# Padding the operands of linears to another offset from the weights

## What was changed

A `Split` can be given a pad: an unused tile of so many bytes per partition, allocated before its two halves. The hidden tiles of the FFNs, `memn`, `mem_o`, `sc_in` and `px` get 64 bytes, `mixed` gets 128; the FFN behind a PLE gets none, as it lies behind the pad of `px`, and so does `ple_xn`. All that is allocated behind a pad within the scope moves with it. No instruction is added or taken away.

```diff
 class Split:
-    def __init__(self, k, name, tiles, stack=None, width=T):
+    def __init__(self, k, name, tiles, stack=None, width=T, pad=0):
+        if pad:
+            k.sb(name + "_pad", [P, pad // 4], F32, stack)
         self.hi = k.sb(name + "_hi", [P, tiles, width], F32R, stack)
         self.lo = k.sb(name + "_lo", [P, tiles, width], F32R, stack)
...
-    def ffn(self, name, then, post_gain=None):
+    def ffn(self, name, then, post_gain=None, pad=64):
         with ExitStack() as scope:
-            hid = Split(self, name + "_hidden", FT, scope)
+            hid = Split(self, name + "_hidden", FT, scope, pad=pad)
...
-            mem.x = Split(self, "memn", KT, scope)
+            mem.x = Split(self, "memn", KT, scope, pad=64)
...
-            m.mixed = mixed = Split(self, "mixed", KT, late)
+            m.mixed = mixed = Split(self, "mixed", KT, late, pad=128)
...
-            m.o = Split(self, "mem_o", KT, scope)
+            m.o = Split(self, "mem_o", KT, scope, pad=64)
...
-            yain = Split(self, f"m2{L}_sc_in", KT, inner)
+            yain = Split(self, f"m2{L}_sc_in", KT, inner, pad=64)
...
-        s.px = Split(self, f"ple{L}_px", 2, scope)
+        s.px = Split(self, f"ple{L}_px", 2, scope, pad=64)
         s.xn = Split(self, f"ple{L}_xn", KT, scope)
...
-                self.ffn(f"g2{i}", self.pre_norm(self.h, self.h_tok, f"ple_norm_2{i}", s.xn))
+                self.ffn(f"g2{i}", self.pre_norm(self.h, self.h_tok, f"ple_norm_2{i}", s.xn), pad=0)
```

## What the kernel has to compute

```python
def swiglu(x, w_gate, w_up, w_down):
    return (jax.nn.silu(x @ w_gate) * (x @ w_up)) @ w_down

def memory_cross_attention(h, m, w_q, w_kv, w_o): ...

def second_block(...):
    for i in range(DEPTH_2):
        h = h + 0.5 * swiglu_2(rmsnorm(h, ffn1_norm[i]), ffn1_wg[i], ffn1_wu[i], ffn1_wd[i])
        h = h + hybrid_mixer_2(rmsnorm(h, mix_norm[i]), ...)
        h = h + 0.5 * swiglu_2(rmsnorm(h, ffn2_norm[i]), ffn2_wg[i], ffn2_wu[i], ffn2_wd[i])
        gate = jax.nn.sigmoid(rmsnorm(h, ple_norm[i]) @ ple_w_gate[i])
        h = h + gate * (p[i] @ ple_w_proj[i])
```

## Where the time went without the edit

| what | value |
|---|---|
| median of 3 runs | 2411.43 us |
| profiled execution, its time | 2415.11 us |
| its span | 2413.3 us |
| mean granted TensorE clock | 0.971 |
| TensorE matmul busy | 2276.0 us (94%), 18686 matmuls |
| VectorE, ScalarE busy | 1547.9 us (64%), 1217.5 us (50%) |
| chain that ended last | TensorE 76%, of it 67% matmuls into `acc` |
| idle of TensorE on `acc` matmuls behind the `w_lo` split | 49.6 us |
| matmuls (three of each weight tile) on `xn` | 10944 |
| on the hidden tiles of `f1` and `f2`, of the four others | 1056, 2112 |
| on `sc_in`, `ple_xn`, `mixed`, `mem_o`, `px` | 384, 384, 192, 192, 96 |
| on `memn`, moving 256 columns, and as the loaded side | 192, 96 |

### Profiler output for the unedited kernel

One profiled execution on the slowest core, in us unless ns is written; L12 is line 12 of the kernel. 1 busy time (PEld: TensorE's weight loads), 2 busy tenths in 40 slices (PEclk: granted clock), 3 DMA queues, 4 the chain that ended last, 5 costly groups with the idle time before them and its releaser, 6 DMA issues.

```text
span 2413.3 us, 42670 instructions
## 1 busy us (share of the span) xinstructions
PE 2276.0 (94%) x18686; PEld 2228.1 (92%) x18686; DVE 1547.9 (64%) x2036; ACT 1217.5 (50%) x1626; POOL 6.0 (0%) x12
## 2 busy tenths in 40 slices
PE   7998899888999999998999999999999999999997
PEld 7998888788999899998898999999999989999997
DVE  5655675465664765577767666566557776667655
ACT  5444544355444544554766544454445466645443
POOL 0000000000000000000000000000000000000000
PEclk9998899998999999999999999999999999999998
DMA  7654331243655465455444656556545544455652
GB/s 212 194 180 140 106 104 62 73 146 98 188 187 184 140 201 186 145 168 156 124 131 160 190 182 191 173 152 202 190 157 158 162 134 126 147 190 176 198 187 84
DMA packets 261674, 379.23 MB, mean 157 GB/s; under 512 B 11536, under 2 KB 146704, under 8 KB 261360
## 3 DMA queue, kind: packets, MB, share of 16 engines
q1 hardware_dynamic: 260880, 373.69, 49.6%
q0 software_dynamic: 608, 2.82, 0.4%
HBM read 375.42 MB, written 1.05 MB: 156 GB/s over the span
## 4 chain that ended last, share of the span: by engine, by line
PE 76%; DVE 14%; ACT 7%; issue 2%; DMA 1%; ACTq 0%; SPq 0%; DVEq 0%
PE acc L1015 67%; PE small L1015 8%; DVE w_lo L1429 5%; ACT w_hi L2097 2%; DVE m_x L1517 1%; ACT squares L2118 1%; DVE squares L1449 1%; ACT xn_hi L2110 1%; DVE m_bc L1517 1%; DVE m_conv_out L1517 1%; DVE m_conv_in L1845 0%; DMA w_raw<-w_in_dram 0%; ACT m_x L2155 0%; DVE h L1478 0%; DMA h<-x_t_dram 0%
## 5 line engine op out<-in xcount | busy, mean ns | idle before, releaser
L1429 DVE TENSOR_TENSOR w_lo<-w_raw,w_hi 128x1024 fp32r<-128x1024 f32 x708 | 853.0, 1223 | 542.6 <-ACT w_hi L2097 541.6
L1015 PE MATMUL acc<-xn_hi,w_hi 128*128 128x256 f32 x3648 | 1043.7, 286 | 52.8 <-DVE w_lo L1429 43.5
L1015 PE MATMUL acc<-xn_lo,w_hi 128*128 128x256 f32 x3648 | 1027.1, 282 | 0.0
L1015 PE MATMUL acc<-xn_hi,w_lo 128*128 128x256 f32 x3648 | 1026.6, 281 | 0.0
L2097 ACT CAST w_hi<-w_raw 128x1024 fp32r<-128x1024 f32 x708 | 724.8, 1046 | 490.0 <-PE acc L1015 469.2
L1015 PEld LDWEIGHTS acc<-xn_hi,w_hi 128*128 128x128 f32 x3648 | 700.4, 192 | 60.2 <-DVE w_lo L1429 48.0
L1015 PEld LDWEIGHTS acc<-xn_lo,w_hi 128*128 128x128 f32 x3648 | 703.5, 193 | 1.5 <-issue 1.4
L1015 PEld LDWEIGHTS acc<-xn_hi,w_lo 128*128 128x128 f32 x3648 | 700.0, 192 | 0.0
L1015 PE MATMUL acc<-g_hidden_hi,w_lo 128*128 128x256 f32 x704 | 199.3, 283 | 0.0
L1015 PE MATMUL acc<-g_hidden_hi,w_hi 128*128 128x256 f32 x704 | 199.3, 283 | 0.0
L1015 PE MATMUL acc<-g_hidden_lo,w_hi 128*128 128x256 f32 x704 | 199.2, 283 | 0.0
(11 more groups left out here) (364 smaller groups left out, 3013.9 us busy)
## 6 DMA issues: line engine op xcount, KB each, us to landing
w_raw<-w_in_dram SPq DMA_DIRECT2D x188, 512.0 KB, 3.8
w_raw<-ffn_wg_dram SPq DMA_DIRECT2D x88, 512.0 KB, 4.6
w_raw<-ffn_wu_dram SPq DMA_DIRECT2D x88, 512.0 KB, 4.0
w_raw<-ffn_wd_dram SPq DMA_DIRECT2D x88, 512.0 KB, 3.8
w_raw<-ffn_w_gate_dram SPq DMA_DIRECT2D x44, 512.0 KB, 4.7
w_raw<-ffn_w_up_dram SPq DMA_DIRECT2D x44, 512.0 KB, 4.2
w_raw<-ffn_w_down_dram SPq DMA_DIRECT2D x44, 512.0 KB, 3.9
w_raw<-m_w_out_dram SPq DMA_DIRECT2D x32, 512.0 KB, 4.5
```

The lines of the kernel that those rows point to most:

```text
L1015: return e.matmul(out, lhs, rhs, start=start, stop=True, skip_group_check=True)
L1429: e.tensor_tensor(lo, k.raw_view(i), hi.bitcast(F32), SUB).then_inc(dve.inc("w_lo", i), 1)
```

## Timing with the edit

New time over old: 0.9958, so close to no change.

The kernel after takes 2400.22 us (median of 14 runs, 2390.12 to 2412.04) against 2411.35 us before (14 runs beside it): ratio 0.9958, 95% interval 0.9943 to 0.9972, so 7 to 14 us less. The profiled execution took 2390.12 us with a span of 2388.3 us. It is the shortest of the 14, and lies 25 us under the profile before; the medians lie only 11.1 us apart. What belongs to the change has to be separated from what differs between any two executions.

What follows compares the result with a forecast made beforehand. TensorE, busy 94% of the span, was taken to bound the kernel; 4704 matmuls at 2.2 ns make 10.3 us, counted at about three quarters, 8 us, with a little returning as waits: 2403 us, range 2398 to 2411.

Steps and rivals of the forecast that it cites:

- The main cause: In back-to-back down projections, matmul spacing hangs on the offset of the operand loaded beside the weights: 120.0 against 117.8 ns.
- The price of 2.2 ns: First FFN: down matmuls on hidden tiles start every 120.0 ns, gate/up on xn every 117.8; over 4704 matmuls, 10.3 us.
- The discount to three quarters: Over all moved operands: about three quarters of 10.3 us counted, 8 us, from median durations of merged, xn and sc_in.
- waits for weight splits: On TensorE: a little of the saving comes back as these waits, where PE already stands idle 49.6 us.
- The way to a slower time: Attention and scans: roughly 2,400 small matmuls fall on bad offsets, 2.2 ns each, hidden tiles no faster: 2417 us.

## Review

### Why the prediction was right

**The main cause held.** The pace of a matmul depends on the distance, modulo 512 bytes, between its moving operand and the weights loaded beside it. At 0 the matmuls of the hidden tiles start every 120.0 ns, at 64 every 117.8 ns, and 3168 of them make 7.0 us: the six down projections fell from 379.36 to 372.41 us. The other moved linears gave 2.6 us more. The whole kernel fell from 2411.35 to 2400.22 us (ratio 0.9958, 0.9943 to 0.9972). Two runs show the cause. With every pad set to 512 bytes, so that the tiles moved but kept their distance modulo 512, the kernel took 2410.45 us beside 2413.24 of before. With the weights moved so that xn, at its old address, came to distance 0, xn slowed to 120.0 ns and the kernel took 2448.65 us beside 2413.24; the hidden tiles, moved along with the weights, kept 120.0 ns.

**The price of 2.2 ns came out right by luck.** The prediction took 117.8 ns as the pace of a well placed operand, from the first gate/up projection alone. It is one of two: f2's gate/up projection in the same trace held 356 matmuls in 40 us, 113.3 ns, and a price taken there would have been 6.7 ns. The difference came out right because hidden tiles at 64 land on 117.8 ns in all six stages, even behind a gate/up projection at 113.3. With the hidden tiles at 448 as xn is, they inherit its pace: that run took 2392.73 us beside 2413.24.

**The discount to three quarters was wrong.** The prediction counted 8 of 10.3 us, because merged lasted 278 ns in median, 2 above xn, and sc_in lay only 4 above merged. The medians mixed two paces: before, `merged` ran at 113.3 ns in one layer and 117.8 in the other; after, it runs at 117.8 in both and lasts 279 ns. Its two layers before, with 178 and 172 matmuls in 20 us:

```profile
1347.00:1367.00 20.00, 20.00 (x178) 20.00 (x178) 13.33 (x15) 10.18 (x13) 0.00 (x0) 1.00 0.60 184
2153.00:2173.00 20.00, 20.00 (x172) 20.00 (x171) 13.16 (x14) 9.23 (x12) 0.00 (x0) 1.00 0.59 186
```

No quarter was missing in the pace: hidden tiles gained 2.2 ns in full, `sc_in` went from 118.5 to 114.8 ns on average, `mixed` from 119.9 to 113.4. The stages gained 9.6 us; stalls took some back (the two `ple_xn` stages grew from 49.25 to 50.05 us, though their pace fell to 117.8 ns), and the 96 matmuls with `memn` as the loaded side, counted among the moved, gained nothing (38.79 us before, 39.04 after). Between the medians lie 11.1 us (7 to 14) where 8 were forecast, inside the range.

**Almost nothing came back as waits for weight splits.** The prediction let a little of the gain return there. The wait stood at 49.6 us before and stands at 49.8 us after, as the list of TensorE's waits has it:

```profile
PE acc L1017 <- DVE w_lo L1431: 49.8, 25, 16.2
```

**The way to a slower time was not taken.** It had the pads shift the neighbours, and roughly 2,400 small matmuls of attention and scans onto bad distances, while the hidden tiles don't get faster. The hidden tiles did get faster. The trace has 1838 matmuls into `small` in all; at 2.2 ns they would cost 4.0 us, not 5.3. Where one of them follows another within 200 ns, the starts lie 100.1 ns apart on average before and 100.4 after, and they take 8% of the chain that ended last in both profiles.

**Two operands, two ports.** Moving the weights alone took xn, at an unchanged address, from 113.3 or 117.8 ns to 120.0. The Trainium skill, SBUF — State Buffer, section "Who interferes with whom", gives TensorE two independent SBUF read ports, one for the moving operand and one for the weight load, and as its single rule that only the pair of ports shared by VectorE and GpSimd contends. By that rule the distance between the two operands would change nothing. The run with the weights moved disagrees, and the measurement decides. The Trainium skill, TensorE: Matmul & The Clock Gate, section "Back-to-back issue gap", has the spacing of a stream of loads and matmuls set by both; the runs agree in that xn at one address is spaced otherwise when only the weights are moved.

**What stays open.** One run gave each stage a distance of its own. Hidden tiles at 96 and 128 started every 120.0 ns, as at 0; at 32 every 116.7 ns, at 192 and 320 every 117.8, at 448 every 113.3. The runs show which distances are slow, not what in the chip collides, nor why 96 is slow and 32 and 64 are not. What draws a stage at 448 into 113.3 or 117.8 ns is open too; no run set it on purpose. On one operand the pace nearly always settles within the first 24 matmuls after a break and then stays to the end of the unbroken run. The six profiles show one exception in 259 unbroken runs of at least 60 matmuls: before, at 1886.96 us, xn went from 113.3 to 117.8 ns with no wait in sight.

### What to carry to other kernels

When TensorE runs back to back, compare the spacing of starts between stages of equal shape, not their durations: differences of 2 to 7 ns a matmul are whole microseconds over thousands. If the spacing goes with the operand, look at its address against the weights' modulo 512 bytes, and try more than one distance; here hidden tiles at 448 ran at 113.3 ns in four stages of six, where the 64 that the change chose gave 117.8 in all. Price such a change from several stages, and expect one pair of profiles to differ by more than the change does.

### What was not expected

- Two paces for one and the same code: 113.3 and 117.8 ns on xn at an unchanged address. In the profiles at hand, 2 of 6 gate/up projections were slow before, none after, 1 with the pads of 512, 2 with the hidden tiles at 448, 3 with a distance of its own for each stage. Together with stalls it accounts for 12 us between the two profiles before and after. How much of the 24 us over which runs of the kernel before spread it makes up is not shown.
- After the change, the step from xn at 448 to a hidden tile at 64 brought all six down projections to 117.8 ns behind gate/up projections at 113.3 ns. Yet 64 does not exclude 113.3: `merged` of the first layer had it before.
- A pace between: 116.7 ns at distance 32, 346 matmuls in 40 us.
